# Two homes for the back-transposed convolution, and the last block's product and store in two halves

## The edit

`hcs` gets a second buffer, used by the odd rounds, in place 9 of the weights' ring. Place 9 holds slot 9 until the end of wave 0, and was given to slot 19 in round 5; slots 19, 20 and 21 are now loaded together, behind the landing of the last store from the second buffer (chunk 7) and of the read of `hcp`'s chunk 7 from it. `conv_back(c)` waits for the store of round `c - 2`. In the last round the store of chunk 6 is issued ahead of the loads of `hT`, `cs2` and the window, not behind them. Apart from that, the last block's product in `final` is made in two halves of 1,024 columns, each stored on its own.

```diff
         Tc = [at(f"Tc{i}", Z + 40960 + 4096 * i, [128, 64, 32], BF16) for i in range(2)]
         hx = [at(f"hx{i}", Z + 49152 + 8704 * i, [128, NT, 32, 17], BF16) for i in range(2)]
         ys = at("ys", Z + 66560, [128, 32, 128], BF16)
-        hcs = at("hcs", Z + 75264, [128, 4096], BF16)
+
+        hcs = [at("hcs0", Z + 75264, [128, 4096], BF16), at("hcs1", RING_BASE + 9 * 8192, [128, 4096], BF16)]
         cgs = at("cgs", Z + 83456, [128, 8, 512], BF16)
 
         qT = [at(f"qT{i}", Z + 8192 + 16384 * i, [128, 8, 512], BF16) for i in range(2)]
@@ -398,7 +399,7 @@
         tc_in = [sem(f"tc_in{i}") for i in range(2)]
         hx_in = [sem(f"hx_in{i}") for i in range(2)]
         cg_out = [sem(f"cg_out{i}") for i in range(2)]
-        hc_out = sem("hc_out")
+        hc_out = [sem(f"hc_out{i}") for i in range(2)]
         win_in = [sem(f"win_in{i}") for i in range(2)]
         mix_out = [sem(f"mix_out{i}") for i in range(2)]
         hc_in = [sem(f"hc_in{i}") for i in range(2)]
@@ -640,7 +641,12 @@
             def store_y(n):
                 b = rbuf(n)
                 e.wait_ge(fin_done, n + 1)
-                e.dma_start(out=y[128 * n:128 * n + 128, :], in_=r[b][:, :]).then_inc(y_out[b], 16)
+                if n < 31:
+                    e.dma_start(out=y[128 * n:128 * n + 128, :], in_=r[b][:, :]).then_inc(y_out[b], 16)
+                else:
+                    e.dma_start(out=y[128 * n:128 * n + 128, 0:1024], in_=r[b][:, 0:1024]).then_inc(y_out[b], 16)
+                    e.wait_ge(fin_done, n + 2)
+                    e.dma_start(out=y[128 * n:128 * n + 128, 1024:2048], in_=r[b][:, 1024:2048]).then_inc(y_out[b], 16)
 
             load_x(0)
             e.dma_start(out=identf[:, 0:128], in_=ident_d).then_inc(const_in, 16)
@@ -694,31 +700,34 @@
 
             def store_hc(c):
                 e.wait_ge(trb_done, 4 * (c + 1))
-                e.dma_start(out=hc_d[:, :, c, :].rearrange("t p x -> p t x"), in_=hcs[:, :].rearrange("p (t x) -> p t x", t=NT)).then_inc(hc_out, 16)
+                e.dma_start(out=hc_d[:, :, c, :].rearrange("t p x -> p t x"), in_=hcs[c % 2][:, :].rearrange("p (t x) -> p t x", t=NT)).then_inc(hc_out[c % 2], 16)
 
             for j in range(NT):
+                if j == NT - 1:
+                    store_hc(j - 1)
                 load_ht(j + 1)
                 if j == NT - 1:
                     load_cs2(0)
                     load_cs2(1)
                     e.wait_ge(halo_out, 64)
                     load_win(0)
-                if j > 0:
+                elif j > 0:
                     store_hc(j - 1)
                 e.wait_ge(cgate_done, 8 * j + 4)
                 e.dma_start(out=cg_d[j, :, 0:4, :], in_=cgs[:, 0:4, :]).then_inc(cg_out[0], 16)
                 if j == NT - 1:
-                    e.wait_ge(hc_out, 16 * 7)
+                    e.wait_ge(hc_out[0], 64)
+                    e.wait_ge(hc_out[1], 48)
                     e.wait_ge(pe_unit, unit_value[("cg", NT - 1, 5)])
                     e.dma_start(out=hcp[:, 0:7, :], in_=hc_d[0, :, 0:7, :]).then_inc(hcp_in, 16)
                     e.wait_ge(trb_done, 4 * j + 1)
-                    e.dma_start(out=hcp[:, 7, :], in_=hcs[:, 0:512]).then_inc(hcp7_in, 16)
+                    e.dma_start(out=hcp[:, 7, :], in_=hcs[j % 2][:, 0:512]).then_inc(hcp7_in, 16)
                     store_hc(j)
                 e.wait_ge(cgate_done, 8 * j + 8)
                 e.dma_start(out=cg_d[j, :, 4:8, :], in_=cgs[:, 4:8, :]).then_inc(cg_out[1], 16)
                 load_hx(j + 2)
 
-            e.wait_ge(hc_out, 128)
+            e.wait_ge(hc_out[1], 64)
             load_win(1)
             e.wait_ge(cg_out[0], 128)
             e.wait_ge(cg_out[1], 128)
@@ -774,7 +783,7 @@
                         load_mixm(j + 1)
             store_y(31)
             for b in range(3):
-                e.wait_ge(y_out[b], 16 * len(r_users[b]))
+                e.wait_ge(y_out[b], 16 * (len(r_users[b]) + (1 if b == rbuf(31) else 0)))
 
         @block.gpsimd
         def _(e):
@@ -852,16 +861,18 @@
                     if s < 4:
                         load_w(RING + s)
             for j in range(NT):
-                if j < 6:
+                if j < 5:
                     e.wait_ge(pe_unit, unit_value[("cg", j, 0)])
                     load_w(14 + j)
                 if j == NT - 1:
+                    e.wait_ge(hc_out[1], 64)
+                    e.wait_ge(hcp7_in, 16)
+                    load_w(19)
                     load_w(20)
                     load_w(21)
                 spread(j + 2)
                 load_tc(j + 4)
             e.wait_ge(hcp_out, 16)
-            e.wait_ge(hcp7_in, 16)
             for L in range(22, NSLOT):
                 load_w(L)
             e.wait_ge(tb_done, 32)
@@ -1347,9 +1358,12 @@
             def conv_back(c):
 
                 e.wait_ge(cve_done, 8 * c + 8)
-                e.wait_ge(hc_out, 16 * c)
+                if c >= 2:
+                    e.wait_ge(hc_out[c % 2], 16 * (c // 2))
+                elif c == 1:
+                    e.wait_ge(pe_unit, unit_value[slot_last_fill(9)])
                 for i in range(4):
-                    e.transpose(out=hcs[:, 1024 * i:1024 * i + 1024].rearrange("p (v t) -> p v t", t=32),
+                    e.transpose(out=hcs[c % 2][:, 1024 * i:1024 * i + 1024].rearrange("p (v t) -> p v t", t=32),
                                 in_=ys[:, :, 32 * i:32 * i + 32].rearrange("p a v -> p v a")).then_inc(trb_done, 1)
 
             def q_rope(t):
@@ -1492,7 +1506,8 @@
                 e.tensor_scalar(out=s, in0=s, scalar1=1.0 / D, scalar2=1e-6, op0=ALU.mult, op1=ALU.add).then_inc(fin_ms, 1)
                 e.wait_ge(fin_pow, n + 1)
                 rb = r[rbuf(n)]
-                e.scalar_tensor_tensor(out=rb[:, :], in0=rb[:, :], scalar=s, in1=gfin[:, :], op0=ALU.mult, op1=ALU.mult).then_inc(fin_done, 1)
+                for c0, c1 in ((0, 2048),) if n < 31 else ((0, 1024), (1024, 2048)):
+                    e.scalar_tensor_tensor(out=rb[:, c0:c1], in0=rb[:, c0:c1], scalar=s, in1=gfin[:, c0:c1], op0=ALU.mult, op1=ALU.mult).then_inc(fin_done, 1)
 
             tail_n = ordinals([(j, s - 2) for j, s in W0_ORDER if s >= 2 and j < NT - 1])
             e.wait_ge(const_in, 32)
```

## What the kernel has to compute

```python
def conformer_conv(u_val, u_glu, w_dw, b_dw, ln_g, ln_b, w_pw):
    h = u_val * jax.nn.sigmoid(u_glu)
    pad = CONV_WIDTH // 2
    h = lax.conv_general_dilated(
        h, w_dw[:, None, :].astype(h.dtype),
        window_strides=(1,), padding=[(pad, pad)],
        dimension_numbers=("NWC", "WIO", "NWC"),
        feature_group_count=C_CONV) + b_dw
    h = jax.nn.silu(layer_norm(h, ln_g, ln_b))
    return h @ w_pw
...
    h = rms_norm(x, norm_g)
    z = h @ w_in
    c_val, c_glu, c_gate, q, k, v, a_gate = jnp.split(z, split_points, axis=-1)
    conv_out = conformer_conv(c_val, c_glu, w_dw, b_dw, ln_g, ln_b, w_pw) * jax.nn.silu(c_gate)
    attn_out = banded_sink_attention(q, k, v, sink) * jax.nn.silu(a_gate)
    mix = jnp.concatenate([conv_out, attn_out], axis=-1) @ w_out
    return x + mix                      # then rms_norm(.., final_norm_g) gives y
```

## Baseline

| what | value |
|---|---|
| time, median of 3 (lowest to highest) | 2070.11 us (2069.61 to 2071.58) |
| the profiled execution's own time, and its span | 2069.5 us, 2067.9 us (cores 2056.9 to 2067.9) |
| TensorE matmul, VectorE, ScalarE busy | 97%, 63%, 48% of the span |
| TensorE in slice 18 of 40 (about 879 to 931 us) | between 80% and 90% busy |
| VectorE idle before a transpose to `hcs`, for a store of `hcs` | 15.9 us, once |
| `store_hc`, issue to landing, shortest, median, longest of 8 | 3.7, 17.9, 25.6 us |
| stores and loads issued by SyncE in round 7 | `hT` at 850.64, `cs2` at 851.70, window at 854.13, `hcs` of chunk 6 at 858.36, `hcs` of chunk 7 at 891.5 us |
| weight load of slot 20, issued | 857.21 us |
| the last product of `final` | starts 2061.39, takes 2.35 us |

### Profiler output for the unedited kernel

The page is one execution under the profiler, slowest core; times in us unless marked ns, Lnnn a source line. Parts: engine busy times, 40 slices in busy tenths (PEclk is TensorE's granted clock), DMA queues, the critical chain, the costliest instruction groups (busy, mean ns, idle before and its releaser), DMA issues.

```text
span 2067.9 us, 33428 instructions; the slowest of 8 cores (2056.9 to 2067.9 us)
## 1 busy us (share of the span) xinstructions
PE 1998.9 (97%) x10784; PEld 984.0 (48%) x10784; DVE 1297.7 (63%) x1870; ACT 984.0 (48%) x1856; POOL 145.0 (7%) x231
## 2 busy tenths in 40 slices
PE   5899999999999999989999999999899999999998
PEld 3554555455444555534445555554444444444443
DVE  3446556655635465468887888788665675566563
ACT  4332342234101111148998888888753444345331
POOL 1000000000141133000000000000000000000000
PEclk9999999999999999999999999999999999999999
DMA  9785654564295787641115121214654534543333
GB/s 221 181 229 176 218 187 149 177 223 169 86 207 177 210 232 208 178 152 50 49 52 148 37 88 52 88 47 109 168 187 158 182 139 159 183 155 148 147 129 136
DMA packets 80919, 309.68 MB, mean 150 GB/s; under 512 B 8176, under 2 KB 42096, under 8 KB 56688
## 3 DMA queue, kind: packets, MB, share of 16 engines
q1 hardware_dynamic: 74992, 269.79, 37.9%
q0 software_dynamic: 5760, 37.75, 10.6%
HBM read 242.63 MB, written 102.50 MB: 167 GB/s over the span
## 4 chain that ended last, share of the span: by engine, by line
PE 89%; DMA 5%; DVE 3%; issue 1%; ACT 1%; SPq 0%; DVEq 0%; POOLq 0%; ACTq 0%; POOL 0%
PE bank L898 52%; PE bank L999 21%; PE bank L986 5%; PE bank L907 3%; DMA xin<-xs 2%; PE bank L945 2%; PE bank L953 2%; PE bank L935 2%; DMA hc_d<-hcs 1%; DMA ws<-wsl 1%; PE bank L973 1%; PE bank L974 1%; DMA hx_d<-S 1%; PE bank L926 1%; PE bank L925 1%
## 5 line engine op out<-in xcount | busy, mean ns | idle before, releaser
L898 PE MATMUL bank<-hT,ws 128*128 128x512 bf16 x5376 | 1202.3, 381 | 16.1 <-DVE ag L1369 6.6
L898 PEld LDWEIGHTS bank<-hT,ws 128*128 128x128 bf16 x5376 | 524.2, 98 | 634.6 <-issue 31.4
L1104 ACT ACTIVATE th<-bank 128x512 f32<-128x512 f32 x200 | 116.0, 580 | 611.9 <-PE bank L898 578.3
L999 PE MATMUL bank<-ws,mixC 128*128 128x512 bf16 x1024 | 241.9, 379 | 0.4 <-DVE mixC L1472 0.4
L999 PE MATMUL bank<-ws,mixM 128*128 128x512 bf16 x1024 | 241.9, 379 | 0.0
L1173 ACT ACTIVATE junk<-r 128x512 bf16<-128x512 f32 x128 | 79.9, 624 | 283.9 <-DVE r L1483 256.6
L1483 DVE TENSOR_TENSOR r<-r,bank 128x512 f32<-128x512 f32 x128 | 86.9, 684 | 128.0 <-PE bank L999 127.1
L999 PEld LDWEIGHTS bank<-ws,mixC 128*128 128x128 bf16 x1024 | 100.1, 98 | 121.5 <-issue 0.9
L999 PEld LDWEIGHTS bank<-ws,mixM 128*128 128x128 bf16 x1024 | 100.2, 98 | 120.8
L1309 DVE SCALAR_TENSOR_TENSOR hst<-th,bank 128x512 bf16<-128x512 f32 x64 | 43.8, 685 | 178.7 <-ACT th L1104 178.7
L1115 ACT ACTIVATE P<-sc,nm 128x385 bf16<-128x385 f32 x256 | 154.8, 609 | 2.6 <-DVE nm L1392 1.1
(11 more groups left out here) (109 smaller groups left out, 1858.8 us busy)
## 6 DMA issues: line engine op xcount, KB each, us to landing
xin<-xs SPq DMA_DIRECT2D x32, 1024.0 KB, 8.6
ws<-wsl POOLq DMA_DIRECT2D x32, 1024.0 KB, 14.0
hT<-ht_d SPq DMA_DIRECT2D x16, 2048.0 KB, 12.4
r<-xs SPq DMA_DIRECT2D x32, 1024.0 KB, 5.3
y<-r SPq DMA_DIRECT2D x32, 1024.0 KB, 3.8
ht_d<-hT SPq DMA_DIRECT2D x8, 2048.0 KB, 6.6
xn_d<-xn SPq DMA_DIRECT2D x24, 512.0 KB, 4.5
xt<-xn_d SPq DMA_DIRECT2D x96, 128.0 KB, 4.2
```

The lines of the kernel that those rows point to most:

```text
L898: ins = e.matmul(pb[:, 0:n], lhsT=w3[:, k, col:col + 128], rhs=src[:, k, t0:t0 + n], start=(k == 0), stop=(k == 15))
L999: ins = e.matmul(pb[:, :], lhsT=(mixC, mixM)[kh][j % 2][:, k, blk * 128:blk * 128 + 128], rhs=w8[:, k, :], start=(kh == 0 and k == 0), sto ...
L1104: e.activation(out=t[:, 0:n], in_=banks[bank_of[key]][:, c0:c0 + n], func=AF.Tanh, scale=0.5).then_inc(done, 1)
```

## Measured

New time over old: 0.9966, so close to no change.

The kernel with the change took 2063.95 us (median of 6, 2059.36 to 2066.7) against 2070.02 us before it (median of 6, 2068.22 to 2071.58). The ratio is 0.9966, 95% interval 0.9953 to 0.998. All ratios here leave disturbed runs out, so a ratio can stand beside medians that say something slightly different.

The account below looks back on a forecast made before the run. The prediction took TensorE (97% busy) to bound the kernel. It summed 8 us of TensorE waits where wave 1 meets wave 2 and 0.7 us at the tail to 8.7 us, giving 2061.5 us, range 2057 to 2069.

Parts of the forecast that it names:

- I expect the 2.4 us and most of the 7.2 us to go, 8 us together: Where wave 1 meets wave 2: TensorE's waits for a gate's bank (2.4 us) and LayerNorm squares (7.2 us) shrink by 8 us.
- it runs on into free banks: Behind chunk 6's store: TensorE feels only part of VectorE's 15.9 us idle time, as it continues into free banks.
- whose squares need the read-back of the same stores: LayerNorm sums: TensorE's 7.2 us wait is for squares that need the read-back of the late stores.
- Slice 18's 10 to 20% of idle TensorE time agrees: Profile slice 18: TensorE idle 10 to 20%, 5 to 10 us, taken as agreeing with the 8 us gain.
- so the read-back should come some 10 us earlier: Last round: issuing chunk 6's store ahead of the loads brings the read-back some 10 us earlier.
- Wave 2 passes the gain on: Wave 2 behind the waits is full of TensorE work, so the gain should reach the kernel's end.
- The tail, 0.7 us: Last product (2.35 us) and store (3.8 us) overlap by half a product, less a second issue: 0.7 us gained.
- The strongest other side: Slot 20 shares DMA engines, lands a load late; TensorE waits some 14 us, time near 2075 us; chance of slower 0.08.

## Afterwards

### Why the prediction was right, and the gain it named too large

**The main cause of the measured gain.** Before, the store of convolution chunk 6 landed 23 to 26 us after its issue, since it shared the DMA engines with the loads of weight slots 20 and 21 and stood behind the loads of `hT` (wave 2's first input), `cs2` and the window. VectorE waited 13.1 to 15.9 us for it with the last gates behind, ScalarE, waiting for the gates, came late to the squares for the LayerNorm sums, and TensorE waited for the squares, and then ran at a lower clock for some us. The change ends that wait in two ways at once, each enough by itself: with the second buffer alone and the two weight loads left in place, the store still took 23 to 25 us and the time from wave 1's first transpose to the last LayerNorm sum (the stretch, below) fell from 250.3 to 245.2 us; with one buffer and only the two weight loads held back, the store took 9.5 to 12.6 us and the stretch fell to 245.1 us, the whole kernel to 0.9964 of before (95% interval 0.9946 to 0.9982).

**Direction and range: right.** 2061.5 us was forecast, 2063.95 us measured, inside 2057 to 2069 us; a gain of 8.7 us was forecast, 6.1 us came: 5.1 us in the stretch and 0.95 us at the end.

**The step that was mis-sized: "I expect the 2.4 us and most of the 7.2 us to go, 8 us together".** Measured, the stretch became 5.1 us shorter in the mean of the cores, and 5.8 us on the core that the prediction was read from (251.0 to 245.2 us). The sum took in the 2.4 us that TensorE waits for a gate's bank to be emptied, and most of the 7.2 us that it waits for the squares. Two things were wrong in it. The 2.4 us were not in this stretch: in the trace that wait ends at 644.1 us, 214 us ahead of the store, and in the mean of the cores it is 0.8 us before and after. And of the 7.2 us for the squares 2.6 us stay, two waits of 1.2 to 1.4 us that are the same on every core and in every run without VectorE's long wait: they do not hang on the store. How much of VectorE's wait TensorE could bear, the prediction named only in words ("it runs on into free banks"): 10.8 us of it cost TensorE nothing.

So the waits gave back 4.6 us on that core, and 3.3 us in the mean of the cores (5.9 to 2.6 us). The other 1.2 us there, 1.8 us in the mean, the prediction did not count at all: behind its pause TensorE ran at half its clock for some us, and without the pause it does not. By luck this made up a part of what the sum had too much.

**The path, "whose squares need the read-back of the same stores": not the one that held.** Before, the read-back had landed 8.7 us ahead of the first square; ScalarE came late because it stood behind VectorE's gates. With the second buffer alone and the weights left in place, the read-back was issued about as late as before (219.4 to 221.7 us after the first transpose, 219.5 to 222.3 before), and the squares were in time all the same (230.2 us after it, 233.8 to 236.6 before).

**"Slice 18's 10 to 20% of idle TensorE time agrees": no support.** A bound of 5 to 10 us over 52 us cannot tell 5 from 8; the waits for squares in that slice are 7.2 us by themselves, and 2.6 of them stayed.

**The store ahead of the loads, "so the read-back should come some 10 us earlier": it came earlier, but the new order was not needed for it, and it was worth nothing.** The read-back was issued 211.7 us after the first transpose instead of 222.3 (the slowest core of each kernel), and 211.8 us after it with the second buffer alone, the weights behind it and the store still behind the loads; the stretch is 245.2 us with either order. Made alone, the new order gained nothing (ratio 1.0003): `hT`, now behind the store and beside the weight loads, landed after up to 26.8 us instead of 12.5, and TensorE waited 1.7 to 5.8 us for it instead of for the squares. In the full change the order does no harm, as the weight loads are gone from that time and `hT` landed in 12.0 us.

**Wave 2 passes the gain on: right.** From the last LayerNorm sum to the first pointwise matmul it takes 559.6 us before and 560.1 after, a difference well inside the spread of the cores (557.2 to 561.1).

**The tail, 0.7 us: right, a little low.** 0.95 us, from 9.96 to 9.01 us, and 9.01 us too when made alone.

**The strongest other side, weight slot 20 landing late and TensorE waiting some 14 us for it: did not come.** On none of the eight cores did TensorE wait for a weight slot between 845 and 985 us, though the loads of the three slots behind the last store took 12.8, 21.0 and 30.6 us on the slowest core. But the later load, listed as a risk, was one of the two cures: the prediction counted what the loads would suffer, not what the store of chunk 6 would win when they left.

### What to carry to other kernels

When a transfer is late, look at what else the DMA engines carry at that time before giving it a second buffer: here two weight loads, needed only in wave 2, were issued beside a store that everything waited for, and holding them back did as much as the buffer. Moving the store up in its own queue only handed the delay to the next transfer, so ask who waits for that one. And when a gain is sized from a list of waits, ask for the waits of the stretch alone, take off what the engines behind the wait can bear, and look at the clock behind a pause that goes.

### What the runs showed of the hardware

Two weight loads of 1 MB each on GpSimd's queue made a 1 MB store on SyncE's queue about twice as long: 23 to 26 us with both the weights beside it and the loads ahead of it, 9.5 to 12.6 us with only the loads ahead, 11.1 to 12.7 us with only the weights beside it, 4.9 to 6.2 us with neither. Either delay by itself is some 6 us, and both together are some 19, more than their sum. (In the kernel before, the eight stores of `hcs` alone took 4.9, 18.1 and 25.6 us, shortest, median and longest; the 3.7 and 17.9 us in the table ahead of the change count a read of 128 KB from `hcs` with them.)

TensorE lost more than its waits: in the mean of the cores 5.1 us, of which 3.3 us are waits for squares and 1.8 us are not. In the kernel before, core 6, two stretches behind each other (us, busy time and instructions of each engine, granted clock, DMA share, GB/s), then one on core 4:

```profile
894.00:899.20 5.20, 0.10 (x2) 0.04 (x2) 4.15 (x8) 4.00 (x8) 0.00 (x0) 1.00 0.75 237
899.20:903.00 3.80, 3.08 (x8) 0.84 (x9) 3.59 (x6) 3.01 (x6) 0.00 (x0) 0.55 1.06 426
...
893.00:896.00 3.00, 3.00 (x8) 1.04 (x8) 0.77 (x2) 1.26 (x2) 0.00 (x0) 0.50 1.08 384
```

On core 6 TensorE stood idle through the first and was granted 0.55 of its clock in the second, near the lower of its two levels (1.2 of 2.4 GHz); the matmuls on `hcp` took up to 634 ns there. In the kernel after, without that idle time, the same matmuls took 376 to 379 ns. Of the 5.8 us that this core lost, 4.6 us are waits, so the clock cost some 1.2 us. On core 4, after 3.8 us of idle time, the slower clock also took in the next group of 16 matmuls, 5.42 us where core 6 needed 3.62, and 2.8 of 6.6 us are not waits. In the kernel with only the store moved ahead the same is seen behind the wait for `hT`: 64 matmuls on core 6 took 13.97 us ahead of it and 16.09 us behind it.

```profile
894.07 5.42 PE L898 MATMUL bank<-hT,ws 128*128 128x512 bf16 x16
...
903.04 3.62 PE L898 MATMUL bank<-hT,ws 128*128 128x512 bf16 x16
...
865.97 13.97 PE L900 MATMUL bank<-hT,ws 128*128 128x512 bf16 x64
885.75 16.09 PE L900 MATMUL bank<-hT,ws 128*128 128x512 bf16 x64 [5.81 <-DMA hT<-ht_d]
```

The Trainium skill, "TensorE: Matmul & The Clock Gate", section "What's actually happening", says that the clock follows how busy TensorE has lately been and has these two levels; these rows agree with it, with a granted clock of 1.00 in the row of core 6's pause and of 0.55 and 0.50 in the rows behind a pause.
